# Pool weights multiplied into the input projection's u columns, and first and last tile reordered, in a hybrid decoder layer

### What is the reference?

```python
mod = silu(c) @ w_ada + b_ada
shift, scale, gate = split(mod, 3)
h = layer_norm(x) * (1 + scale) + shift
u_a, z_a, glu_b, z_b = split(h @ w_in + b_in)          # 512, 512, 1024, 512 columns
# per group g of 128 channels: mean of the last (2,4,8,16)[g] tokens, minus the token itself
pooled = causal_multiscale_pool(u_a)
y_a = (einsum("bsgc,gcd->bsgd", pooled, w_pool) + b_pool) * ls_pool * silu(z_a)
v = glu_b[..., :512] * sigmoid(glu_b[..., 512:])
v = silu(layer_norm(causal_depthwise_conv31(v) ) * ln_conv_g + ln_conv_b)
y_b = (v @ w_pw + b_pw) * silu(z_b)
y = concat(y_a, y_b) @ w_out + b_out
return layer_norm(2 ** 0.25 * x + gate * y) * ln_post_g + ln_post_b
```

### What was edited?

w_in's u columns are multiplied by w_pool once per core (32 matmuls of 128 columns on the transposed columns `w_ut`, loaded in place of the u columns of w_in), and `win[:, :, 0:512]` holds the products. So u comes out already mixed, `pooled` is what `group_linear` gave, and `ya_out` reads it from SBUF. The bias of u is multiplied in the same way. In the first tile the products and za come ahead of u, the transposes for tile 1 move, and VectorE makes two of its eight `h_out`; tile 1's GLU no longer waits for `lnv`, which goes behind it. In tile 1 u goes ahead of `pointwise`. In the later tiles VectorE makes `conv_out` around the last `pooled` instead of behind it. The last tile's `stats` and pool half come earlier.

```diff
+            def pool_weights(kc):
+                if kc == 0:
+                    e.wait_ge(S["d_wut"], 16)
+                bk = take("fw", 0, kc)
+                for g in range(4):
+                    ins = e.matmul(bk[:, g * 128:(g + 1) * 128], lhsT=wut[:, g, kc * 128:(kc + 1) * 128],
+                                   rhs=wpool[:, g, :], start=True, stop=True)
+                ins.then_inc(S["fw"], 1)
...
# TensorE
                 if k == 0:
                     for j in range(4):
                         in_proj_halo("ah", j, 8 + j)
+                    for kc in range(8):
+                        pool_weights(kc)
+                    for j in range(4):
+                        in_proj("za", k, j, 4 + j)
                     for j in range(4):
                         in_proj_halo("uh", j, j)
...
+                    for j in range(4):
+                        in_proj("u", k, j, j)
                 if k > 0:
                     pointwise(b)
-                    for g in range(4):
-                        group_linear(b, g)
-                for j in range(4):
-                    in_proj("u", k, j, j)
+                if k != 1:
+                    for j in range(4):
+                        in_proj("u", k, j, j)
                 if k < NT - 1:
...
+                    if k == 0:
+                        transposes(1, 0)
+                        transposes(1, 1)
                     for j in range(4):
                         in_proj("zb", k, j, 16 + j)
                     for i in range(4):
                         conv(k, i)
                     if k == 0:
-                        transposes(1, 0)
-                        transposes(1, 1)
-                        stats(k)
                         transposes(1, 2)
                         transposes(1, 3)
+                        stats(k)
...
                     for i in range(4):
                         conv(k, i)
+                    out_proj(b, 0)
+                    out_proj(b, 1)
+                    stats(k)
                     for j in range(4):
                         in_proj("za", k, j, 4 + j)
-                    stats(k)
                     for j in range(4):
                         in_proj("zb", k, j, 16 + j)
-                    for i in range(6):
+                    for i in range(2, 6):
                         out_proj(b, i)
                     pointwise(k)
-                    for g in range(4):
-                        group_linear(k, g)
# VectorE
+            def pool_weights_out():
+                for kc in range(1, 8, 2):
+                    e.wait_ge(S["fw"], kc + 1)
+                    e.tensor_copy(out=win[:, kc, 0:512], in_=bank("fw", 0, kc)[:]).then_inc(S["wu"], 1)
...
# VectorE, tiles 1 to 6, from ya_out on
                 if more:
                     stats_x(nx + 2)
-                    if k > 0:
-                        stats_x(nx + 3)
-                pooled_out(k, 0)
-                pooled_out(k, 1)
...
-                if k == 1:
-                    for kc in range(4):
-                        fold(kc)
-                pooled_out(k, 2)
-                if k == 1:
-                    for kc in range(4, 8):
-                        fold(kc)
...
+                    if k == 1:
+                        for kc in range(4):
+                            fold(kc)
                     stats_x(nx + 3)
+                    pooled_out(k, 0)
+                    if k == 1:
+                        fold(4)
+                        fold(5)
+                    pooled_out(k, 1)
+                    if k == 1:
+                        fold(6)
+                        fold(7)
+                    conv_out(k, 0)
+                    conv_out(k, 1)
+                    pooled_out(k, 2)
+                    conv_out(k, 2)
+                    conv_out(k, 3)
+                    residual(b, 0)
+                    pooled_out(k, 3)
+                    residual(b, 1)
+                    conv_norm(k)
# ScalarE, first tile
+                    for kc in range(0, 8, 2):
+                        e.wait_ge(S["fw"], kc + 1)
+                        e.activation(out=win[:, kc, 0:512], in_=bank("fw", 0, kc)[:],
+                                     func=AF.Identity).then_inc(S["wua"], 1)
...
# loads by GpSimd's queue
-            for g in (3, 2, 0, 1, 4):
+            for g in (3, 2, 1, 4):
                 if g == 1:
+                    e.dma_start(out=wut, in_=w_ut.rearrange("(g c) k -> c g k", c=128)).then_inc(S["d_wut"], 16)
+                if g == 4:
                     for n in range(5, 8):
                         xt, _, _, _, _, _, sem, _, last = xslot(n)
```

More of the change, by code:

```diff
@@ L73, in pf_groups @@
             order += [("ah", 0, j) for j in range(4)]
+            order += [("fw", 0, j) for j in range(8)]
+            order += [("za", 0, j) for j in range(4)]
             order += [("uh", 0, j) for j in range(4)]
@@ L76, in pf_groups @@
             order += [("gate", 0, 0), ("gate", 0, 1)]
+        if k == 1:
+            order += [("u", k, j) for j in range(4)]
         if k > 0:
-            order += [("pw", b, j) for j in range(4)] + [("gl", b, j) for j in range(4)]
+            order += [("pw", b, j) for j in range(4)]
+        if k != 1:
+            order += [("u", k, j) for j in range(4)]
         if k < NT - 1:
-            order += [(kind, k, j) for kind in ("u", "za", "zb", "cv") for j in range(4)]
+            if k > 0:
+                order += [("za", k, j) for j in range(4)]
+            order += [(kind, k, j) for kind in ("zb", "cv") for j in range(4)]
             if k > 0:
@@ L86, in pf_groups @@
         else:
[L87 to L91, removed]
+            order += [("cv", k, j) for j in range(4)]
+            order += [("op", b, 0), ("op", b, 1), ("st", k, 0)]
+            order += [(kind, k, j) for kind in ("za", "zb") for j in range(4)]
+            order += [("op", b, i) for i in range(2, 6)]
+            order += [("pw", k, j) for j in range(4)]
             order += [("op", b, 6), ("op", b, 7)]
@@ L255, in xslot @@
                 return fbuf[r], fst[r], fmv[r], fve[r], frs[r], fnm[r], "d_xf%d" % r, 16, None
-            m = n if n < 3 else n - 2
+            if n == 8:
+                return x8, lst[3], lmv[3], lve[3], lrs[3], lnm[3], "d_x8", 16, None
+            m = n if n < 3 else n - 2 if n < 8 else n - 3
             r = m % 3
-            last = None if m < 3 else n - 5 if m < 6 else n - 3
+            last = None if m < 3 else n - 5 if m < 6 else n - 4 if m < 9 else n - 3
             sem, cnt = ("d_xs%d" % r, 16) if m // 3 == 1 else ("d_xin%d" % r, 16 * max(1, m // 3))
@@ L345, in sp @@
                 load_x(n)
+            e.wait_ge(S["d_win3"], 16)
+            load_x(8)
             for k in range(NT):
@@ L414, in in_proj @@
                     e.wait_ge(S["htm"], 8)
-                    e.wait_ge(S["d_win%d" % (m // 4)], 16)
-                else:
-                    e.wait_ge(S["ht"], 8 * k)
+                    if m < 4:
+                        e.wait_ge(S["wua"], 4)
+                        e.wait_ge(S["wu"], 4)
+                    else:
+                        e.wait_ge(S["d_win%d" % (m // 4)], 16)
+                else:
+                    e.wait_ge(S["htv"], 2)
+                    e.wait_ge(S["ht"], 8 * k - 2)
                 bk = take(kind, k, i)
@@ L503, in pe @@
             e.wait_ge(S["init"], 5)
-            e.matmul(bk[:, 0:16], lhsT=ident[:], rhs=zcol[:], start=True, stop=False)
+            e.matmul(bk[:, 0:20], lhsT=ident[:], rhs=zcol[:], start=True, stop=False)
+            e.wait_ge(S["d_wpool"], 16)
+            e.wait_ge(S["ubias"], 1)
+            for g in range(4):
+                e.matmul(bk[:, 16 + g:17 + g], lhsT=wpool[:, g, :], rhs=bu16[:, g:g + 1], start=False, stop=False)
             for kc in range(8):
@@ L711, in act @@
                     norm_x(nx + 1)
+                if k == 1:
+                    for j in range(4):
+                        lnv_out(b, j)
                 if k == 0:
+                    for kc in range(0, 8, 2):
+                        e.wait_ge(S["fw"], kc + 1)
+                        e.activation(out=win[:, kc, 0:512], in_=bank("fw", 0, kc)[:],
+                                     func=AF.Identity).then_inc(S["wua"], 1)
+                    for j in range(4):
+                        za_out(k, j)
                     e.wait_ge(S["bmask"], 1)
@@ L719, in act @@
                 u_out(k, 0)
-                if more:
+                if more and k != 1:
                     norm_x(nx + 1 if k == 0 else nx + 2)
@@ L726, in act @@
                     norm_x(nx + 2)
+                    norm_x(nx + 3)
+                if k == 1:
+                    norm_x(nx + 2)
                 if more:
[L728 to L732, removed]
+                    if k > 0:
+                        za_out(k, 0)
+                        za_out(k, 1)
+                        norm_x(nx + 3)
+                        za_out(k, 2)
+                        za_out(k, 3)
```

(94 more changed lines are left out.)

99 lines of the change are left out of this document (60 added, 39 removed), and 3 rows, old and new, of the table SEMS.

### Where does the old version spend its time?

The page is one execution under the profiler, slowest core; times in us unless marked ns, Lnnn a source line. Parts: engine busy times, 40 slices in busy tenths (PEclk is TensorE's granted clock), DMA queues, the critical chain, the costliest instruction groups (busy, mean ns, idle before and its releaser), DMA issues.

```text
span 598.5 us, 12346 instructions; the slowest of 8 cores (590.7 to 598.5 us)
## 1 busy us (share of the span) xinstructions
PE 517.6 (86%) x4121; PEld 266.5 (45%) x4121; DVE 364.7 (61%) x560; ACT 291.7 (49%) x389; POOL 327.1 (55%) x360
## 2 busy tenths in 40 slices
PE   0048996999799989999899999999899999999990
PEld 0043435444454455444544454446444464455440
DVE  3885635286887515871568428761787257626887
ACT  3333348436247267456448256626744654616430
POOL 6300252316537962487437861797158754871696
PEclk9999999899799999999899999999899999999996
DMA  8999999597632594338722590259133542272224
GB/s 157 201 168 176 204 235 175 80 169 249 93 76 81 148 251 64 70 85 233 179 37 80 154 297 13 60 159 302 37 70 103 218 72 40 97 294 56 83 85 160
DMA packets 68175, 82.48 MB, mean 138 GB/s; under 512 B 29937, under 2 KB 52081, under 8 KB 67986
## 3 DMA queue, kind: packets, MB, share of 16 engines
q1 hardware_dynamic: 57794, 64.46, 40.0%
q0 software_dynamic: 10320, 17.24, 17.8%
HBM read 64.57 MB, written 16.78 MB: 136 GB/s over the span
## 4 chain that ended last, share of the span: by engine, by line
PE 34%; POOL 18%; DMA 12%; issue 10%; DVE 10%; ACT 8%; SPq 6%; DVEq 1%; POOLq 0%; ACTq 0%
PE pF L420 20%; PE pF L488 9%; DMA win<-w_in 6%; POOL fball L1172 4%; SPq L339 3%; POOL scr L1144 3%; DMA xin<-x 3%; POOL fball L1174 3%; POOL scr L1148 2%; DVE wout L950 2%; ACT arena L654 2%; SPq L325 2%; PE pF L465 2%; ACT hT L612 2%; DMA arena<-arena 2%
## 5 line engine op out<-in xcount | busy, mean ns | idle before, releaser
L420 PE MATMUL pF<-hT,win 128*128 128x512 bf16 x1280 | 284.3, 383 | 11.6 <-DMA win<-w_in 5.5
L420 PEld LDWEIGHTS pF<-hT,win 128*128 128x128 bf16 x1280 | 125.6, 99 | 165.8 <-issue 19.8
L488 PE MATMUL pF<-wout,arena 128*128 128x512 bf16 x448 | 109.8, 389 | 4.4 <-DVE wout L950 4.4
L854 DVE SCALAR_TENSOR_TENSOR arena<-scr,ubuf 128x512 bf16<-128x512 f32 x32 | 22.1, 692 | 106.8 <-POOL scr L1156 35.8
L590 ACT ACTIVATE xn<-xin,lstat 128x1024 bf16<-128x1024 f32 x30 | 37.1, 1242 | 72.9 <-POOL lstat L1123 71.3
L1172 POOL TENSOR_TENSOR fball<-fball,gpbt 128x1024 f32<-128x1024 f32 x28 | 65.8, 2350 | 10.7 <-ACT fball L661 10.7
L488 PEld LDWEIGHTS pF<-wout,arena 128*128 128x128 bf16 x448 | 44.0, 100 | 57.5 <-issue 9.9
L1174 POOL TENSOR_TENSOR fball<-fball,gpbt 128x1024 f32<-128x1024 f32 x28 | 65.9, 2355 | 4.0
L1129 POOL TENSOR_SCALAR fstat<-fstat 128x1 f32<-128x1 f32 x28 | 6.2, 222 | 102.4 <-DVE fstat L904 101.1
L814 DVE SCALAR_TENSOR_TENSOR vsrc<-pF,colt,arena 128x512 bf16<-128x512 f32 x32 | 35.4, 1144 | 36.0 <-ACT arena L619 27.0
L1144 POOL TENSOR_TENSOR scr<-ubuf 128x527 f32<-128x527 f32 x32 | 35.8, 1117 | 33.5 <-DVE arena L854 17.0
(11 more groups left out here) (138 smaller groups left out, 680.1 us busy)
## 6 DMA issues: line engine op xcount, KB each, us to landing
xin<-x SPq DMA_DIRECT2D x30, 512.0 KB, 8.9
fball<-x SPq DMA_DIRECT2D x30, 512.0 KB, 7.3
y<-fball SPq DMA_DIRECT2D x28, 512.0 KB, 2.8
win<-w_in POOLq DMA_DIRECT2D x5, 1024.0 KB, 48.3
v<-vsrc SPq DMA_DIRECT2D x64, 68.0 KB, 2.8
arena<-arena SPq DMA_DIRECT2D x64, 64.0 KB, 2.4
wout<-w_ada POOLq DMA_DIRECT2D x4, 512.0 KB, 18.3
arena<-w_ada POOLq DMA_DIRECT2D x4, 512.0 KB, 28.7
```

The costliest lines, as they stand in the source:

```text
L420: ins = e.matmul(bk[:], lhsT=win[:, kc, m * 128:(m + 1) * 128], rhs=hT[:, kc, :], start=(kc == 0), stop=(kc == 7))
L488: e.matmul(bk[:], lhsT=lhs, rhs=wout[:, kc, h * 512:(h + 1) * 512], start=(kc == 0), stop=False)
```

### What were the times without the change?

| | before |
|---|---|
| median of three runs (lowest to highest) | 598.45 us (597.96 to 599.91) |
| profiled execution, its time | 600.44 us |
| its span on the slowest core (all cores) | 598.5 us (590.7 to 598.5) |
| TensorE matmul busy | 517.6 us, 86% |
| VectorE, GpSimd, ScalarE busy | 364.7, 327.1, 291.7 us |
| mean granted TensorE clock, by core | 0.961 to 0.983 of 2.4 GHz |
| TensorE busy in 270 to 340 us | 66.83 of 70 us |

### Faster or slower?

The edit cost 2.7% of the run time.

| | before | changed |
|---|---|---|
| median of the runs (lowest to highest) | 599.18 us (597.96 to 601.11) | 616.57 us (614.55 to 617.35) |
| ratio, 95% interval | | 1.027 (1.0238 to 1.0302) |
| span of the profiled execution, all cores | 590.7 to 598.5 us | 602.0 to 615.4 us |
| matmul busy, VectorE busy, GpSimd busy | 517.6, 364.7, 327.1 us | 513.1, 389.2, 341.6 us |

The change made the kernel 17.4 us slower. TensorE works less than before, and VectorE and GpSimd are busy for 24.5 and 14.5 us more. Core 6 is the slowest in both profiles, so the rows are of one core.

What follows compares the result with a forecast made beforehand. TensorE, busy 66.83 of 70 us mid-kernel, was taken to set the pace. Gains of 6.9 us (group linears), 7 us (statistics' wait) and 1 us (start) made 15 us off 598.45: 583.5 us, between 576 and 592.

Steps and rivals of the forecast that it cites:

- TensorE sets the pace: Middle of the kernel: TensorE busy 66.83 of 70 us, so work or waits taken from it come off nearly in full.
- the group linears: TensorE, every tile: four matmuls hold it for 0.86 us of each tile; eight sets removed make 6.9 us.
- the statistics' wait: TensorE waits 8.3 us in all for the convolution's eviction behind the last pooled group; new orders give 7 us back.
- the tail doesn't shorten by itself: Last tile: VectorE has caught up with TensorE at the sixth residual, 579.74 us; its work behind that stays the same.
- the start gives 1 us: First tile and tile 1: costs of added matmuls and early transposes against shorter waits and faster matmuls, together 1 us gained.
- the fold's wait: Start: the 4.45 us wait mostly stays, since VectorE must pass the later pointwise evictions first; 1 us counted as gain.
- tile 1's first 64 matmuls: Tile 1, TensorE: they took 16.27 us where 96 took 20.88; 2.4 us can come back if the clock stays up.
- The products: First tile, TensorE: 32 added matmuls of 128 columns, estimated to cost about 2 us.
- The way to the other side that the prediction named: First tile stalls about 10 us, clock falls, later tiles wait for GpSimd's window sums: 603 us; slower had chance 0.05.

### Why was the prediction wrong?

The forecast was 583.5 us, 15 us faster, with a chance of 0.05 for slower; the kernel took 616.57 us, 17.4 us slower than before.

**The main cause is the new order of GpSimd and ScalarE in the last tile.** An output of 128 tokens is finished in three steps: GpSimd makes the reciprocal of its standard deviation (rs), ScalarE scales the rows with it (final), and GpSimd multiplies ln_post_g in and adds ln_post_b (affine). In the last tile the change puts the first rs, final and affine of tile 6 between GpSimd's second and third window sum, and each later rs of tile 6 behind the affine before it, in lines that the shortened diff does not show. The prediction has no term for it. With that pair of moves alone undone the changed kernel took 606.50 us, 10.1 us less; with the whole order of the last tile undone it took 604.67 us. The traces show two ways in which it costs. The last window sum ended at 564.5 us where it ends at 559.5 with the pair undone; VectorE, which takes its work in one fixed order, has its last pooled group, the pool evictions and four residuals (the additions of an output to x) behind it, and they came 5.0 us later. And the finals of tile 6 came 7.8 and 8.1 us apart instead of 6.3 and 6.6, since each rs stood behind an affine. So ScalarE's first square root of the tail, for which VectorE stood 4.86 us, came 8.1 us later, 5.0 with the residuals and 3.1 with the finals. In the kernel before, the last window sum had ended at 541.5 us; most of that distance comes from VectorE's new order in the last tile, which costs little once the pair is undone. From tile 6's root (ScalarE's one square root of the convolution's variance in a tile) to the end the changed kernel needs 117.5 us, the kernel before 103.8, the kernel with the pair undone 108.6 and the one with the whole order undone, VectorE's too, 108.1 (medians of eight cores).

**That TensorE sets the pace, so that what is taken from it comes off the end.** This step failed, and with it 14 of the 15 us: 6.9 for the group linears and 7 for the statistics' wait. Both were taken away as forecast (the wait fell from 8.3 to 1.1 us), and from one tile's root to the next the middle of the kernel went from 63.66 to 64.38 us. TensorE was 95% busy there, yet it was not what closed the tile. Doing each group linear twice in the kernel before, 0.86 us more of TensorE in a tile, left the tiles at 63.72 us. Leaving out one GpSimd addition of 2.35 us, four times a tile, brought them to 61.63 us and the kernel to 586.78 us, and TensorE then was busy for 119.14 of 120 us on a core where it had been for 116.28. So a loop closes each tile, some 2 us later than TensorE alone would: the root, final on ScalarE, rs and affine on GpSimd, the rs of the next tile's x behind them, its norm on ScalarE, the transposes by DMA, the modulation (shift and scale) on ScalarE, and the next root behind that. That each of these waits for the one before follows from the program's order; that GpSimd's part of it sets the time is what the run without the addition shows. Much of TensorE's gain went into other waits. The projections stood 13.7 us for ScalarE's eviction of u, which had been 1.5, and ScalarE itself waited less for the convolution's eviction and more for the transposes. These are its rows in the list of waits, in the kernel before and in the changed one (us in total, times, longest):

```profile
ACT arena L631 <- DVE arena L842: 54.6, 8, 10.7
ACT hT L612 <- DMA hT<-xn: 6.1, 2, 3.5
```

```profile
ACT arena L687 <- DVE arena L914: 16.1, 19, 3.1
ACT hT L668 <- DMA hT<-xn: 23.9, 5, 6.8
```

ScalarE is ready for the modulation sooner and stands for the transposes 17.8 us longer.

**That the tail doesn't shorten by itself, and that what VectorE does behind the last tile's sixth residual stays the same.** That held: from the sixth residual to the end it was 18.8 us before and 19.1 after. But the sixth residual moved from 579.74 to 596.25 us. The prediction looked at VectorE and TensorE there and put nothing for GpSimd's moved rs and affine and ScalarE's moved final ahead of it.

**That the start gives 1 us.** The terms named there add up to 2.1 us and not to 1. The gains came or were exceeded: the fold's wait went from 4.45 to 2.33 us and tile 1's first 64 matmuls from 16.27 to 13.76 us, with the granted clock at 1.00 instead of 0.86. The products took 2.9 us instead of the 2 us estimated. But other waits of the start grew: TensorE stood 6.2 us for the loads of w_ada (1.0 before) and 19.8 us for the norms that its transposes need (17.7 before). Tile 1's root came 0.8 us later (median of eight cores; 2.2 us on the slowest).

**The way to the other side that the prediction named**, stalls at the start of 10 us and later tiles waiting for GpSimd's window sums, 603 us, had the right engine in the wrong place. VectorE's waits for window sums fell from 106.8 to 77.8 us over the whole kernel; the ones that cost time came in the last tile. There the clock did fall behind TensorE's waits: from 561 to 585 us 0.86 was granted, and the two `out_proj` behind the waits took 3.24 and 2.72 us where others took 1.89.

**What was not priced at all: the pool eviction out of SBUF.** The prediction doesn't mention it. It is VectorE's `ya_out`, which adds b_pool and multiplies by silu(z_a). The 28 of tiles 0 to 6 take 1502 ns in the mean instead of 741, 21 us in all. These are minimum, median and maximum ns by source line, in the kernel before and in the changed one:

```profile
L834 DVE SCALAR_TENSOR_TENSOR arena<-pF,colt,arena x28: 729/743/749, 129.6 to 521.7; 128x512 bf16<-128x512 f32 x28
```

```profile
L906 DVE SCALAR_TENSOR_TENSOR arena<-arena,colt x28: 737/1146/2840, 139.9 to 530.8; 128x512 bf16<-128x512 bf16 x28
L906 DVE SCALAR_TENSOR_TENSOR xn<-arena,colt x4: 742/742/743, 565.7 to 567.7; 128x512 bf16<-128x512 bf16 x4
```

The four of the last row run while GpSimd has nothing to do, and take what they took from PSUM. Of the 28, fourteen take 0.74 or 0.75 us, with GpSimd idle or at operations on 128x1 elements. The other fourteen take 1.55 to 2.84 us, up to 2.1 us more, and each of them overlaps one of GpSimd's affine operations or a window sum. The Trainium skill, "SBUF — State Buffer", section "SBUF: two separate sides", says that a VectorE operation with two SBUF inputs and a GpSimd operation that reads SBUF exclude each other: the one that starts first has the shared ports for its whole instruction, and the other waits. The trace agrees: out of PSUM, with one such input less, none of the 28 took over 0.75 us. With pooled passed through an identity matmul into PSUM, beside the last tile's order undone, the stretch from tile 6's root to the end fell from 108.1 to 104.2 us, so about 4 us of the loss belong here. The kernel's time did not fall with it (604.35 beside 604.67 us).

**What stays open.** Where the last 5 us lie is not settled. With the last tile's order undone the kernel takes 604.67 us, and undoing the eviction besides mends the last tile, but the middle tiles read 64.45 us instead of 63.57 and the time stays. That may be no more than scatter: the changed kernel and the two with the whole order or the pair of moves undone have the same order in the middle, and their tiles read 64.38, 63.57 and 64.64 us. What the new order does to the middle is uneven. One after the other, the five intervals from tile 1's root to tile 6's are 64.0, 63.5, 63.6, 63.4 and 63.5 us in the kernel before and 66.7, 65.0, 64.0, 63.3 and 62.5 us in the changed one (medians of eight cores). So the loss is in the first of them, and the last is 1 us shorter than before; the changed kernel may keep some of its gain there. Intervals over 65 us are 2 of 40 in the kernel before and 12 of 40 in the changed one, on different cores, at granted clocks of 0.97 to 1.00, as most others; their cause was not looked for. The products and the first tile's order were not tried apart.

### What carries over to other kernels?

A busy share near 95% does not prove that an engine paces a loop: add a little work to it in the kernel before, and see whether the period moves. Before an operation is moved ahead in an engine's fixed order, follow what it waits for on the other engines, above all in the last tile, where everything behind it lies on the path. An operand moved from PSUM to SBUF is not free for VectorE where GpSimd works at the same time.

### What did the hardware show unexpectedly?

Two small GpSimd operations on 128x1 elements, which took 0.22 and 0.26 us nearly everywhere else, took 2.14 and 2.80 us in the last tile of the changed kernel. The first began at 543.00 us, while VectorE subtracted two SBUF tensors of 128x2048 (from 542.03, 3.03 us instead of 2.28), and the second at 546.03 us, beside VectorE's multiplication of the same size (from 545.88, 2.29 us) and the `pooled` behind it (from 548.09, 0.69 us). VectorE's subtraction in turn had begun beside a window sum of GpSimd that ran until 542.91 us. So in these rows either engine is held up beside the other.
